# A hybrid decoder layer on one core: other order of VectorE's work in a part's last group, an earlier semaphore for the last product, and one double sum moved from a transfer to VectorE

## The edit

Five edits. The double sum of the third pair (m = 2) is made by VectorE in place of a transfer, and its sums stand in step 4 in place of step 5. In a part's last group the two `pair_of_hidden` stand in steps 0 and 2 (before: 3 and 6), and `moved_low` of the group before stands in step 9, or 8 in the last part (before: 10). In "seven_wide" the first pair's sums of the first body stand in step 1 in place of 0. The first product of "residual" waits for the gate's sum, not for SiLU.

```diff
-SUMMED_BY_TRANSFERS = (0, 1, 2)
-GROUP_SUMS_AT = (2, 5, 5)
-HIDDEN_PAIRS_AT = (3, 6)
+SUMMED_BY_TRANSFERS = (0, 1)
+GROUP_SUMS_AT = (2, 5, 4)
+HIDDEN_PAIRS_AT = (0, 2)
...
                     if n == 10:
                         seven_ups(ph, i)
                         if at_end and ph["all_moved"] and ph["h_build"] is None:
-                            moved_low(i - 1, g - 1)
                             seven_hidden(ph, i)
                             turn_blocks(s)
                     if n == 9:
                         seven_gate(ph, i)
                     seven_low(ph, i, n + 2, ph["next_kn"] if at_end and n >= 9 else ph["kn"])
-                    if n == 9:
-                        seven_halves()
                     for m in range(3):
                         if n == GROUP_SUMS_AT[m]:
                             sum_blocks(ph, i, m)
                     if n == 7:
                         first_gate(ph, i)
-                    if n == 10 and not at_first and not (at_end and ph["all_moved"] and ph["h_build"] is None):
+                    if not at_first and n == (10 if not at_end else 9 if ph["all_moved"] else 8):
                         moved_low(i - 1, g - 1)
+                    if n == 9:
+                        seven_halves()
...
-                        if n in (0, 2):
+                        if n in (1 - w, 2):
                             sum_blocks(ph, w, n // 2)
...
                         if ending:
-                            pe.wait_ge(silu_done, last_group)
+                            pe.wait_ge(seven_step, 6 * ph["gates_done"] - 2)
```

## The computation

```python
def _swiglu(x, w_gate, w_up, w_down):
    return (jax.nn.silu(x @ w_gate) * (x @ w_up)) @ w_down

x = x + 0.5 * _swiglu(_rmsnorm(x, ffn1_norm), ffn1_w_gate, ffn1_w_up, ffn1_w_down)
u = _rmsnorm(x, mix_norm) @ w_in             # 4 heads of differential, 8 of stick-breaking attention
...
x = x + concat(a_out, b_out) @ w_out
x = x + 0.5 * _swiglu(_rmsnorm(x, ffn2_norm), ffn2_w_gate, ffn2_w_up, ffn2_w_down)
x = _rmsnorm(x, final_norm)
```

## Baseline

| | |
|---|---|
| median of 3 runs | 1822.91 us (1822.37 to 1823.04) |
| the profiled execution: time, span | 1822.59 us, 1820.8 us |
| granted TensorE clock | 0.996 |
| TensorE (PE) busy | 1796.0 us, 99% |
| VectorE (DVE) busy | 1434.1 us, 79% |
| ScalarE (ACT) busy | 994.9 us, 55% |
| GpSimd (POOL) busy | 94.0 us; its 60 accumulating transfers L671 are 72.4 us of it |
| VectorE in one group in mid-part (95.0 to 136.7 us) | 37.0 of 41.7 us |

### One profiled run, no edit

One profiled execution on the slowest core, in us unless ns is written; L12 is line 12 of the kernel. 1 busy time (PEld: TensorE's weight loads), 2 busy tenths in 40 slices (PEclk: granted clock), 3 DMA queues, 4 the chain that ended last, 5 costly groups with the idle time before them and its releaser, 6 DMA issues.

```text
span 1820.8 us, 21462 instructions
## 1 busy us (share of the span) xinstructions
PE 1796.0 (99%) x8236; PEld 1487.7 (82%) x8236; DVE 1434.1 (79%) x1719; ACT 994.9 (55%) x1232; POOL 94.0 (5%) x79
## 2 busy tenths in 40 slices
PE   9999999999999999999999999999999999999998
PEld 7887788887888888888888888887788887888877
DVE  7889888889888877666666567889888888668865
ACT  7555445555545645555656455555445555345544
POOL 0100000110000000100000000000000110000000
PEclk9999999999999999999999999999999999999998
DMA  8888558886688858655465466888657887578853
GB/s 321 248 253 236 201 204 228 249 254 192 202 245 246 263 167 254 205 179 167 155 196 164 156 229 218 232 253 233 214 195 227 258 247 256 204 217 266 249 167 112
DMA packets 251093, 398.74 MB, mean 219 GB/s; under 512 B 18160, under 2 KB 96752, under 8 KB 250992
## 3 DMA queue, kind: packets, MB, share of 16 engines
q1 hardware_dynamic: 233760, 364.44, 59.4%
q0 software_dynamic: 16320, 31.46, 10.8%
q10 hardware_dynamic: 912, 1.48, 0.2%
HBM read 378.31 MB, written 2.10 MB: 209 GB/s over the span
## 4 chain that ended last, share of the span: by engine, by line
PE 87%; DVE 9%; DMA 1%; SPq 1%; issue 1%; ACT 0%; DVEq 0%; POOL 0%
PE psum L2024 51%; PE psum L2078 17%; PE psum L1937 7%; PE psum L2039 6%; DVE w_split L1335 4%; PE psum L1942 4%; DMA w_raw<-in_ffn_down 1%; SPq L554 1%; DVE strip_sum L1390 0%; DVE w_split L1185 0%; DVE squares L1380 0%; DVE w_raw L1352 0%; DMA w_raw<-in_ffn_up 0%; DMA w_raw<-in_ffn_gate 0%; DVE w_raw L1350 0%
## 5 line engine op out<-in xcount | busy, mean ns | idle before, releaser
L835 ACT ACTIVATE w_split<-w_raw 128x1024 fp32r<-128x1024 f32 (+2 forms) x560 | 551.4, 1001 | 482.4 <-PE psum L2024 279.0
L1335 DVE TENSOR_TENSOR w_split<-w_raw,w_split 128x1024 fp32r<-128x1024 f32 (+2 forms) x560 | 623.8, 1148 | 113.5 <-ACT w_split L835 107.8
L2024 PE MATMUL psum<-w_split,x_split 128*128 128x512 f32 x2832 | 657.0, 391 | 1.7 <-DVE w_split L1335 1.2
L2024 PEld LDWEIGHTS psum<-w_split,x_split 128*128 128x128 f32 x2832 | 528.9, 188 | 117.3 <-DVE w_split L1335 6.2
L2024 PE MATMUL psum<-w_split,h_planes 128*128 128x512 f32 x1920 | 440.3, 390 | 4.4 <-DVE h_planes L1434 2.9
L2024 PEld LDWEIGHTS psum<-w_split,h_planes 128*128 128x128 f32 x1920 | 359.6, 188 | 81.4 <-issue 4.1
L1185 DVE TENSOR_TENSOR w_split<-w_raw,w_split 128x1024 fp32r<-128x1024 f32 (+1 forms) x244 | 283.9, 1189 | 94.6 <-ACT w_split L719 93.0
L719 ACT ACTIVATE w_split<-w_raw 128x1024 fp32r<-128x1024 f32 (+1 forms) x244 | 246.7, 1032 | 204.1 <-PE psum L2024 146.7
L2078 PE MATMUL psum<-w_split,pair_sums 128*128 128x512 f32 x624 | 162.7, 389 | 0.0
L2078 PE MATMUL psum<-w_split,x_split 128*128 128x512 f32 x540 | 142.4, 390 | 0.0
L2078 PEld LDWEIGHTS psum<-w_split,pair_sums 128*128 128x128 f32 x624 | 117.1, 188 | 24.3
(11 more groups left out here) (247 smaller groups left out, 1215.8 us busy)
## 6 DMA issues: line engine op xcount, KB each, us to landing
w_raw<-in_ffn_down SPq DMA_DIRECT2D x64, 1024.0 KB, 6.1
w_raw<-in_ffn_up SPq DMA_DIRECT2D x47, 1024.0 KB, 5.6
w_raw<-in_ffn_gate SPq DMA_DIRECT2D x46, 1024.0 KB, 7.5
w_raw<-in_ffn_gate SPq DMA_DIRECT2D x82, 512.0 KB, 4.3
w_raw<-in_ffn_up SPq DMA_DIRECT2D x80, 512.0 KB, 5.3
w_raw<-in_ffn_up POOLq DMA_DIRECT2D x60, 512.0 KB, 6.2
w_raw<-in_w_in SPq DMA_DIRECT2D x48, 512.0 KB, 4.6
w_raw<-in_w_in SPq DMA_DIRECT2D x24, 1024.0 KB, 5.2
```

The lines of the kernel that those rows point to most:

```text
L835: nc.scalar.activation(w_split[:, split_at(c), 0, part[0]:part[1]], w[:, part[0]:part[1]], ACT.Copy).then_inc(hi_made, 1)
L1335: nc.vector.tensor_tensor(w_split[:, split_at(c), 1, part], w[:, part], w_split[:, split_at(c), 0, part].bitcast(F32), ALU.subtract).then_ ...
L2024: ins = mm(psum[:, bank + t, :], x[:, a, t * P:(t + 1) * P], w[:, b, k, :], start=kk == from_ and (a, b) == (0, 0) and t in begins, stop=k ...
```

## On the chip

Run time went up by 1.3%.

The change made the kernel slower: 1846.44 us (1845.52 to 1847.59, 3 runs) against 1822.91 us before, a ratio of 1.0132 with a 95% interval of 1.0112 to 1.0152, that is 23.5 us more. The prediction said slower, 1838 us with a range of 1828 to 1846; the time lies 0.4 us above that range.

The account below looks back on a forecast made before the run. The prediction took TensorE to bound the kernel, waiting only some 18 us in all. It summed 1822.9 + 26 - 10 = 1839 us and predicted 1838 us, range 1828 to 1846, with chance 0.88 for slower.

Parts of the forecast that it names:

- the cost term: Before job 8 in every group: a new wait of about 1.3 us, 20 x 1.3 = 26 us in all.
- VectorE has over 4 us idle in a group, but not at this place: VectorE's list ahead of job 8: no gap there, so the third pair's sums, about 2.6 us, delay the second pair's.
- a new wait before job 8 in every group: TensorE wants job 8 at 122.56 us but has its first half near 123.9: about 1.3 us of wait.
- Nothing later gives it back: After job 8 in each of 20 groups: the new wait of about 1.3 us is never recovered.
- The other edits win 9 to 11 us: Waits before the last product, at transitions to down products and some smaller ones mostly go: 9 to 11 us together.
- the 3.5 us put down for the last product: The 4.3 us wait before it: earlier moved_low and the wait on the gate remove about 3.5 us.
- The waits at the transitions into the down products: From a part to its down product: waits of 4.0 and 2.9 us mostly go.
- The way to the other side: In the groups: VectorE starts job 6's low part earlier, no wait appears, only gains stay: 1812 us; chance of faster 0.08.
- The double sum costs 1.22 us: The third pair's double sum takes 1.22 us of VectorE in each of 20 groups.

## Looking back

### Why the prediction was right in its direction and too low

**The main cause** is the place of the third pair's sums in VectorE's list. TensorE works a group of 512 columns as 11 jobs, and job 8 needs the sums of the second pair of weight blocks. The change puts the third pair's sums ahead of the second pair's, whose end releases ScalarE's high part of job 8, then VectorE's low part, then TensorE. So 1.22 us of double sum and 1.4 us of single sums that nobody waits for yet delay a product that is due. In every one of the 20 groups TensorE waits before job 8. With the double sum moved to VectorE alone, and its sums ahead of the second pair's, the kernel took 1856.41 us, 33.5 us more than before. With exactly the work of the changed kernel, but the third pair's sums behind the second pair's, it took 1821.95 us, where the changed kernel took 1846.44 us. So 24.5 us hang on the place and only 9.0 us on the amount (1821.95 us against 1812.97 us with the third pair's double sum left to the transfer and all the other edits kept).

**The step that failed** is the cost term, 20 x 1.3 = 26 us. Its mechanism was right, its size was not: the moved sum costs 33.5 us. It took the lateness of one product, rounded down, for the whole cost of a group, and took the cost of a plain group for all there is.

Point by point:

- *VectorE has over 4 us idle in a group, but not at this place; a new wait before job 8 in every group.* Right. The prediction's chain was VectorE's second-pair sums at 121.55 us, the first half of job 8's low part near 123.9 us, TensorE due at 122.56 us: 1.34 us late. Measured, with the whole group shifted by the 1.2 us that the group before had already lost, TensorE was due at 123.78 us and began at 125.12 us: again 1.34 us.
- *So about 1.3 us a group, 20 x 1.3 = 26 us.* Too small. Each group in mid-part grew by 1.49 us (41.68 to 43.17 us). The part that was left out comes after the wait: job 8 took 2.86 us from its first matmul to the first of job 9, where it took 2.73 us before; its first six matmuls alone account for nearly all of this (their second three start 0.80 us after the first three, in place of 0.68 us). So the late start is 1.34 us and the slower restart 0.13 us. Over 20 groups, 1.49 in place of 1.3 us is some 4 us, of which the restart is 2.6 us and the rest mostly the rounding of 1.34 to 1.3.
- *Nothing later gives it back.* Right, but the sum also took it that nothing later adds, and that was wrong. Set beside the kernel with the other edits alone, the changed kernel loses 21.0 us in the 14 intervals from mixed job to mixed job, 9.8 us in the six last groups of a part (1.35 to 1.89 us each), 1.0 us in what stands between those and the next group, and 2.1 us after the start of the last product, less 0.6 us ahead of the first of these groups: 33.3 us by the traces, 33.5 by the medians. Of the 2.1 us about 1.5 are TensorE's clock, which in the trace of the changed kernel stands at half for 3.4 us there and in the other trace does not; 0.3 us is a longer wait for VectorE (2.52 in place of 2.23 us). With 33.5 us in place of 26, and the 9.9 us won, the sum is right: 1822.9 + 33.5 - 9.9 = 1846.5 us.
- *The other edits win 9 to 11 us.* Right as a sum: alone they took the kernel to 1812.97 us, 9.9 us faster. The split was less right. Of the 3.5 us put down for the last product, the trace with only the end's edits (the earlier low part and the earlier semaphore) shows 4.4 us won at its start and a new wait of 2.24 us given back at the turn of the last hidden block; that kernel took 1818.83 us, 4.0 us less than before. The waits at the transitions into the down products went only in part: in the changed kernel a single one of 1.6 us stands in three of them, where two, of 1.0 and 1.2 us, stood before.
- *The way to the other side, VectorE having room for the sums after all.* It did not. VectorE's start on job 6 is set by ScalarE (1.15 us of VectorE's idle time there ended with ScalarE's part before, 1.16 us after), and ScalarE's part by TensorE being done with a buffer (0.79 us of idle time, before and after). From there VectorE's list runs without a gap up to the end of the second pair's sums.
- *The double sum costs 1.22 us.* Right, 1.22 us in the trace after as well. The Trainium skill, page "VectorE: DVE Perf Modes", section on the TRN2 errata, gives (N + 151) / 0.96 ns for a float32 tensor_tensor addition; for N = 1024 this is an estimate of 1224 ns, and the trace agrees.

### What to carry to other kernels

Where engines work through fixed lists, idle time cannot be added up over a group. Ask of a piece of work that is to be moved: which step of the list does it stand ahead of, who waits for that step, and how much slack has it at that place. The same 2.6 us of sums cost about 0.3 us a group in mid-part behind the sums that the next product needs, and about 1.5 us ahead of them, each set beside a kernel whose transfer makes the double sum. Over the whole kernel that is 9.0 and 33.5 us.

When a wait before TensorE is taken away at the end of a stage, look at the next thing that TensorE will ask of the same engine: that engine's list has grown no shorter, and part of the gain can come back as a new wait. Here 4.4 us were won at the start of the last product, and 2.24 us of new wait stood a few us behind it.

To price a new wait, take the shift of a marker that comes once in each period, rather than the wait as the profile lists it. The listed 1.19 us stood for 1.49 us of period.

### What the runs showed of the hardware that was not expected

- A wait cost TensorE more here than its length in the list: 1.19 us listed, 1.49 us in the period. About 0.15 us is overlap that the modelled end of the matmul before hides (1.34 us late against 1.19 listed), and 0.13 us is the slower restart (2.86 in place of 2.73 us for the 12 matmuls of job 8). A short delay may show in no list at all: with the sums behind, 0.27 us a group were lost inside a line of nine matmuls (2.47 us in place of 2.20), with no wait named.
- Twenty more waits of 1.2 us did not lower TensorE's clock: it was granted in full (2.4 GHz) from about 5 us until after the start of the last product, before and after the change. Single waits near the end did precede a fall to half (1.2 GHz) for 3.4 us: from 1739.2 us in the kernel before, behind a wait of 4.3 us, and from 1765.7 us in the changed kernel, around the end of a wait of 2.5 us. With the other edits alone a wait of 2.2 us at the same place was followed by no fall, and with the end's edits alone one of 2.2 us was; what decides it is open. Since the kernels before and after both have the fall, none of the 23.5 us between them comes from it.
